# Expert places used again, PE's branch moved ahead of the last quad, and six projection units as single-pass products

## The chip, the cores and the metric

The kernel runs on one core of one Trainium2 chip. The metric is the device time of one execution in microseconds. Before the change it is 732.34 us, the median of three runs (731.94 to 733.83).

## The reference

One sequence of 256 tokens with 1024 channels goes through two layers, all in float32. Each layer is a mixer and a mixture of experts, each behind an RMS norm and with a residual add; a last norm follows. Layer 0's mixer is an mLSTM beside a short gated convolution. Layer 1's mixer is an S5 state-space model (input u) beside an HGRN2 gated recurrence (inputs q, f, i, g):

```python
def mixer_cd(xn, w_in, ...):
    proj = xn @ w_in
    u, q, fg, ig, og = jnp.split(proj, _offsets(CD_SIZES), axis=-1)
    y_s5 = s5_mixer(u, ...)
    log_f = jnp.logaddexp(jnp.log(lb), jnp.log1p(-lb) + jax.nn.log_sigmoid(heads(fg)))
    k = -jnp.expm1(log_f)
    o = hgrn2_chunkwise(heads(q), log_f, k, heads(ig))
    o = head_rmsnorm(o, out_norm) * jax.nn.silu(heads(og))
    return jnp.concatenate([y_s5, o], axis=-1) @ w_out
```

The experts (32 of them, each token takes 2 of one group of 8) compute `silu(x @ w_gate[e]) * (x @ w_up[e])` and then `@ w_down[e]`, weighted and added. All 32 experts' three matrices are read in both layers: 96 matrices of 1 MB a layer.

## The kernel before, in words

Every engine has one program, and semaphores order them. All weights come as units of 1 MB (128 partitions x 2048 float32). SyncE issues their loads in one fixed order; before each it waits until the place that the unit goes to is free, so whatever stands behind such a wait in its program is late too. The places are a ring of 12 slots (`ring`, semaphores `loaded` and `done`) and, in the expert stages, some tiles outside it that happen to be idle (`spare`: ET, GT, SIN, COS, XT, late, and high[0] to high[2], the upper end of the arena).

Stages in order: the input projection of layer 0 (14 units, one as plain float32 products and 13 as three single-pass products of high and low parts, line 1842), its mixer and output projection (4 units); the experts of layer 0; the input projection of layer 1 (10 units: u, f, q, i, g with two each; `plan1`, lines 1583, 1586 and 2005), with the S5 and HGRN2 work between the units; its output projection (4 units, three single-pass products); the experts of layer 1; the last norm.

**The expert stage** (`moe`). Eight quads of four experts. Unit m of a layer is expert 4i + r of quad i: m = 12i + r for gate, 12i + 4 + r for up, 12i + 8 + r for down. PE gathers the tokens, multiplies by gate and up (line 1676), transposes, multiplies by down (1697) and combines (1708). In the last quad (`last_down`) the down weights come in two halves, and PE does the first half of the columns while the second is under way; `keep_warm` issues products that nothing reads, so that PE does not idle. Before the change `plan_moe` gives a unit of `spare[layer]` its tile, once in a layer, and each other unit the next slot of the ring. So the 13th unit that goes to the ring waits for the first, and so on.

After the last quad each engine reads how many further quads there are (none, for these inputs) and branches over their code: PE at lines 1791 to 1793, DVE at 1276, ACT at 682.

**The mixer of layer 1.** The normalised rows XN are transposed by PE (1570) and scaled by DVE into XT (895). Then PE works through the units. A plain unit is 16 float32 products with 256 columns, shown as 32 records. Between its halves PE does S5 input products (`s5_in`, 1926), S5 output products (`s5_out`, 1942) and the HGRN2 level products (`level`, lines 1955 to 1971). ACT copies each unit's result (832 to 842). DVE's order is fixed: S5 groups 0 and 1 (`s5_states`, 1455 to 1466, `s5_products`, 1474 to 1483), the gates from f (1495, 1496), S5 group 2, the running sums of log f (1502), group 3 and the levels (`level_scale`, 1443, 1444; `level_copy`). GpSimd makes the levels' arguments (600, 601) and ACT their exponentials (802). One ring slot, `lent`, is on loan in this stage for two level buffers.

The same memory can be read as float32 (`ring`, `arena`) and as the type that a single-pass product takes (`ring_lo`, `hi_parts`, `mix_parts`). A split is x = high + low, with high the rounded copy (ACT) and low = x - high (DVE or GpSimd); a product is then high*high + high*low + low*high.

Of the kernel before, what the change touches and what calls it, by code (L numbers as in the profile page):

```python
# [7 lines left out]
F32 = mybir.dt.float32  # L8
# [57 lines left out]
def hybrid_trunk(nc, x, norm_mix, norm_ffn, norm_final, ab_w_in, ab_gate_bias, ab_head_norm,  # L66
# [5 lines left out]
    with ctx:  # L72
# [78 lines left out]
        class Carve:  # L151
# [3 lines left out]
            def __call__(self, *shape, dt=F32):  # L155
# [88 lines left out]
        place = late[:, 0:UNIT]  # L244
        spare = [{6: ETf, 8: GTf, 9: high[1], 10: high[2], 14: SINf, 16: COSf, 17: high[0], 18: XTf},
                 {6: ETf, 8: GTf, 9: high[2], 10: high[1], 12: place, 14: high[0], 16: SINf, 17: COSf, 18: XTf}]
# [15 lines left out]
        spare_in = {m: sem(f"spare_in{m}") for m in sorted({m for homes in spare for m in homes})}  # L262
        spare_n = {m: 0 for m in spare_in}
# [58 lines left out]
        split += [(s, n, h, h == 0 and m < 3) for m, (_, s, n) in enumerate(outs1) for h in range(2)]  # L322

# [90 lines left out]
        def _(sp):  # L414
            def load(dst, src, s, n):
                if n > 1:
                    sp.wait_ge(done[s], n - 1)
                sp.dma_start(dst, src).then_inc(loaded[s], 16)

# [7 lines left out]
            def free_spare(layer, m):  # L427

                home = spare[layer][m]
                if home is XTf:  # L430
                    sp.wait_ge(logit_psum, layer + 1)
                elif home is SINf or home is COSf or (layer == 0 and home is high[0]):
                    _, s, n = (outs0, outs1)[layer][-1]
                    sp.wait_ge(done[s], n)
                elif layer == 0 and home is GTf:
                    sp.wait_ge(bcast_psum, 2)
                elif layer == 0 and home is not ETf:
                    sp.wait_ge(conv_ready, NH)
                    if home is high[2]:
# [3 lines left out]
                elif home is ETf or home is GTf:  # L443
                    sp.wait_ge(y_psum, NH)
                elif home is high[2]:
# [4 lines left out]
            def experts(layer):  # L450
# [18 lines left out]
                for i in range(NQ):  # L469
                    for k in range(3):  # L470
                        for r in range(QE):
# [3 lines left out]
                            if used is None:  # L475
# [3 lines left out]
                            if layer == 1 and landed is loaded[lent] and n == lent_free + 1:  # L479
                                sp.wait_ge(lpsum, 8)  # L480
                            if i == NQ - 1 and k == 2:
# [1592 lines left out]
```

## Time and profile before

| what | us |
|---|---|
| median of the runs | 732.34 |
| the profiled execution | 735.27 |
| its span, first to last instruction | 733.5 |
| PE busy | 624.3 (85%) |
| DVE, ACT, GpSimd busy | 296.6, 164.4, 96.3 |
| mean granted TensorE clock | 0.944 |
| moved by DMA | 240.96 MB |

Times in the rows count from the first instruction. A row of the timeline has start, duration, engine, line, operation, tiles (out<-in), shape, number of records, and in brackets the engine's idle time before it with what ended it. An engine's name with a q is its sequencer, which waits, branches and issues DMAs. A row can join up to four or more issues of SyncE; its duration then includes the waits between them. A landing is the time from issue to the arrival of the data. In the stretches (windows) the clock column is the granted share of 2.4 GHz, and the last two columns are the busy share of the DMA engines and GB/s.

### The profile page before, as it was taken

The page shows a single profiled execution, that of the slowest core. Times are in us where ns is not written, and L with a number is a line of the kernel's source. Part 1 is how long each engine was busy: PE and PEld are TensorE (multiplying, and loading weights), DVE is VectorE, ACT ScalarE, POOL GpSimd, SP SyncE. Part 2 cuts the span into 40 slices and gives each one's busy share as a digit, 9 for nine tenths or more (in the row PEclk, how much of TensorE's full clock was granted, in tenths as well). Part 3 has the DMA queues.
Part 4 walks back from the last instruction along what each step waited for, and adds up shares of the span by engine and source line. Part 5 has one row for each costly group of instructions (what it writes and reads, how often), then busy time and mean ns, then how long its engine had stood idle before and what let it go on. Part 6 is the DMA issues. An engine that isn't in the chain of part 4 may idle for free.

```text
span 733.5 us, 13427 instructions
## 1 busy us (share of the span) xinstructions
PE 624.3 (85%) x5905; PEld 453.5 (62%) x5905; DVE 296.6 (40%) x699; ACT 164.4 (22%) x237; POOL 96.3 (13%) x65
## 2 busy tenths in 40 slices
PE   8999989999968696697599999999999596875884
PEld 6999987865534354355287887888655254442461
DVE  3702387681344244610309769766711010110103
ACT  4545334402200000021310222663000000000003
POOL 4786600000000000420000046000000000000000
PEclk9999999999998898989899999999999998989899
DMA  9989465889999999999993332489798999999992
GB/s 275 325 259 387 169 235 206 288 347 405 386 423 420 420 421 420 419 422 400 355 359 143 115 108 70 172 345 393 304 392 336 424 421 420 421 420 422 422 395 78
DMA packets 71384, 240.96 MB, mean 329 GB/s; under 512 B 15612, under 2 KB 40216, under 8 KB 47768
## 3 DMA queue, kind: packets, MB, share of 16 engines
q1 hardware_dynamic: 70168, 237.92, 83.7%
q10 hardware_dynamic: 1152, 2.11, 0.8%
q8 instruction: 50, 0.82, 0.5%
q14 instruction: 14, 0.11, 0.0%
HBM read 238.96 MB, written 1.05 MB: 327 GB/s over the span
## 4 chain that ended last, share of the span: by engine, by line
PE 49%; DMA 31%; DVE 13%; issue 2%; ACT 2%; SPq 2%; POOL 1%; ACTq 0%; DVEq 0%; POOLq 0%
DMA ring<-in_moe_w_up_dram 31%; PE pair L1676 11%; PE pair L1842 8%; PE pair L1583 5%; PE pair L1604 5%; PE pair L1697 3%; PE pair L1660 2%; PE bank L1604 2%; SPq L484 2%; PE pair L1708 2%; PE pair L1586 1%; PE pair L1558 1%; PE pair L1926 1%; PE pair L2005 1%; DVE XT L895 1%
## 5 line engine op out<-in xcount | busy, mean ns | idle before, releaser
L1676 PE MATMUL pair<-ring,arena 128*32 128x256 f32 x1872 | 137.2, 435 | 62.4 <-DMA ring<-in_moe_w_up_dram 44.7
L1676 PEld LDWEIGHTS pair<-ring,arena 128*32 128x32 f32 x1872 | 78.4, 124 | 117.1 <-issue 91.3
L1241 DVE TENSOR_TENSOR arena<-arena,pair 128x256 f32<-128x256 f32 x16 | 6.7, 421 | 237.8 <-PE pair L1676 237.7
L1697 PE MATMUL pair<-ring,arena 128*32 128x512 f32 x464 | 58.6, 595 | 8.5 <-DVE arena L1233 4.3
L1660 PEld LDWEIGHTS pair<-arena,XN 128*128 128x128 f32 x512 | 58.4, 192 | 6.9 <-issue 5.8
L1660 PE MATMUL pair<-arena,XN 128*128 128x128 f32 x512 | 61.4, 278 | 1.0 <-DVE arena L1215 1.0
L662 ACT ACTIVATE arena<-pair 128x512 f32<-128x512 f32 x16 | 9.6, 597 | 233.6 <-PE pair L1697 233.6
L1842 PE MATMUL pair<-hi_parts 128*128 128x256 f32 x208 | 60.1, 289 | 2.1 <-DVE arena L1377 2.1
L574 POOL TENSOR_TENSOR ring_lo<-ring,hi_parts 128x1024 fp32r<-128x1024 f32 x23 | 57.0, 2490 | 28.2 <-ACT hi_parts L729 27.9
L729 ACT ACTIVATE hi_parts<-ring 128x1024 fp32r<-128x1024 f32 x42 | 43.8, 1055 | 32.3 <-PE pair L1842 19.4
L1842 PEld LDWEIGHTS pair<-hi_parts 128*128 128x128 f32 x208 | 40.7, 195 | 2.7 <-DVE arena L1377 2.3
L1842 PE MATMUL pair<-XT_lo,hi_parts 128*128 128x256 f32 x144 | 41.4, 288 | 0.0
L1842 PE MATMUL pair<-hi_parts,ring_lo 128*128 128x256 f32 x144 | 41.4, 287 | 0.0
L1697 PEld LDWEIGHTS pair<-ring,arena 128*32 128x32 f32 x464 | 16.8, 109 | 34.7 <-issue 23.5
L1583 PE MATMUL pair<-XT,ring 128*128 128x256 f32 x160 | 38.0, 396 | 0.0
L1708 PE MATMUL pair<-arena 128*128 128x512 f32 x64 | 34.5, 621 | 3.3 <-ACT arena L666 1.7
L1233 DVE TENSOR_TENSOR arena<-pair,NW 128x512 f32<-128x512 f32 x32 | 21.9, 690 | 33.6 <-PE pair L1660 33.6
L660 ACT ACTIVATE arena<-pair 128x256 f32<-128x256 f32 x16 | 6.1, 383 | 126.4 <-PE pair L1676 126.4
L1583 PEld LDWEIGHTS pair<-XT,ring 128*128 128x128 f32 x160 | 31.0, 197 | 5.2 <-issue 0.4
L1708 PE MATMUL bank<-arena 128*128 128x512 f32 x64 | 32.7, 592 | 0.0
L577 POOL TENSOR_TENSOR COS<-iota,late 128x2048 f32<-128x2048 f32 x1 | 3.6, 3608 | 212.5 <-DVE chmask L1202 212.5
L1604 PE MATMUL pair<-hi_parts,mix_parts 128*128 128x512 f32 x80 | 27.5, 410 | 2.9 <-DVE ring_lo L934 2.9
(450 smaller groups left out, 1030.7 us busy)
## 6 DMA issues: line engine op xcount, KB each, us to landing
ring<-in_moe_w_gate_dram SPq DMA_DIRECT2D x61, 1024.0 KB, 16.8
ring<-in_moe_w_up_dram SPq DMA_DIRECT2D x56, 1024.0 KB, 18.4
ring<-in_moe_w_down_dram SPq DMA_DIRECT2D x50, 1024.0 KB, 18.6
ring<-in_ab_w_in_dram SPq DMA_DIRECT2D x14, 1024.0 KB, 11.2
ring<-in_cd_w_in_dram SPq DMA_DIRECT2D x10, 1024.0 KB, 12.3
ring<-in_moe_w_down_dram SPq DMA_DIRECT2D x16, 512.0 KB, 15.0
ring<-in_ab_w_out_dram SPq DMA_DIRECT2D x4, 1024.0 KB, 12.4
arena<-in_moe_w_down_dram SPq DMA_DIRECT2D x4, 1024.0 KB, 6.5
```

What stands on the lines that cost most here:

```text
L484: sp.dma_start(to, src(k, i * QE + r)).then_inc(landed, 16)
L574: pool.tensor_tensor(w_lo, w, w_hi.bitcast(F32), ALU.subtract).then_inc(lo_ready, 1)
L662: sc.activation(Y[:, 0:512], bank[0][:, :], ACT.Copy).then_inc(sems.of("y"), 1)
L729: sc.activation(w_hi, w, ACT.Copy).then_inc(hi_ready, 1)
L1233: v.tensor_tensor(XG[:, 4 * g:4 * g + 4, :], bank[g][:, :].rearrange("p (c t) -> p c t", t=P), NW[:, 2 * layer + 1, 4 * g:4 * g + 4].unsqu ...
L1583: ins = mm(ps[g], w[:, c, g * P:(g + 1) * P], XT[:, c, :], start=c == 0, stop=c == KC - 1)
L1604: ins = mm(bank[first + 2 * b + n][:, :], m, w[:, cut_n], start=start and k == 0 and j == 0, stop=stop and k == 1 and j == 2)
L1660: ins = mm(bank[c // 4][:, (c % 4) * P:(c % 4 + 1) * P], xc[:, b, c, :], S[:, b], start=b == 0, stop=b == NB - 1)
L1676: ins = mm((up_ps if k else gate_ps)[cols_of[r], :], XG[:, c, cols_of[r]], w[:, c, :], start=c == 0, stop=c == KC - 1)
L1697: ins = mm(bank[n][cols_of[r], :], HT[:, c, cols_of[r]], w[:, c, n * 512:(n + 1) * 512], start=c == 0, stop=c == 1)
L1708: ins = mm(bank[4 + 2 * b + n][:, :], Q[:, b], Y[:, n * 512:(n + 1) * 512], start=start, stop=stop)
L1842: ins = mm(ps[g], wt, xs, start=cx == 0 and m == 0, stop=cx == KC - 1 and m == 2)
```

## The change

The diff makes these edits.

1. Places outside the ring get a name and a pair of semaphores each. `plan_moe` keeps a queue of places in the order of their units; a unit takes the next place of the queue, passing over those that may not be used again (in layer 0 ET, GT, SIN, COS, which hold S5 tables by then; in layer 1 ET; XT not in the last four units). GpSimd's memset of `A` moves behind the last combine of layer 0, because `A` lies in these places.
2. In the last quad `keep_warm(WARM, bank[1])` ahead of the down product goes.
3. PE reads the number of further quads and branches after quad 6. The last quad stands twice in the program, once in each part of the branch.
4. f, q and i of layer 1's input projection (units 2 to 7 of `plan1`) become three single-pass products. ACT makes the high parts (`unit_split`) and XT's, DVE the low ones (`unit_low`). High parts lie in slots of the ring: two free ones, those of the u units once used, and again. Four slots are on loan now and XT's parts have two. SyncE's order of slots is changed to fit, with waits (`came_back`) ahead of the loads of glu, of the output units and of the first expert units; g's two units now go to the slots of f.

```diff
         def plan_moe(layer):
-            plan = []
+            plan, queue, first = [], [], set()
...
             for m in range(3 * E):
                 if m in spare[layer]:
-                    spare_n[m] += 1
-                    plan.append((spare[layer][m], spare_in[m], spare_n[m], None))
+                    at = home_next(spare[layer][m])
+                elif len(first) < SLOTS:
+                    at = ring_next()
+                    first.add(at[0])
                 else:
-                    s, n = take()
-                    plan.append((ring[:, s, :], loaded[s], n, done[s]))
+                    at = queue.pop(0)
+                    while at in homes and (at not in again_in[layer] or (at == "XT" and m >= 3 * E - QE)):
+                        at = queue.pop(0)
+                    if at in homes:
+                        at = home_next(at)
+                    else:
+                        assert at == turn[0]
+                        at = ring_next()
+                queue.append(at[0])
+                plan.append(at[1:])
...
-        lent = turn.pop(0)
-        lent_free = uses[lent]
+        plan1 = [(kind, half, *take()) for kind, half in mix1[0:8]]
+        slot1 = [s for _, _, s, _ in plan1]
+        lent, lent_hi, lent_x, lent_xlo = turn[0:4]
-        plan1 = [(kind, half, *take()) for kind, half in mix1]
+        hi_at = {2: lent, 3: lent_hi, 4: slot1[0], 5: slot1[1], 6: lent_hi, 7: slot1[0]}
+        returned = {lent_hi: plan1[6][2:], slot1[0]: plan1[7][2:], slot1[1]: plan1[5][2:],
+                    lent_x: plan1[7][2:], lent_xlo: plan1[7][2:]}
+        turn[:] = [slot1[2], slot1[3], lent_hi, slot1[0], slot1[4], slot1[1], slot1[5], lent_x, lent_xlo,
+                   slot1[6], slot1[7], lent]
+        plan1 += [(kind, half, *take()) for kind, half in mix1[8:]]
         glu_at = take()
         outs1 = [(pair, *take()) for pair in range(4)]
-        turn.insert(turn.index(plan1[9][2]), lent)
+        turn[4:8] = [slot1[2], lent, lent_hi, slot1[3]]
...
+            def came_back(s):
+                if lending[0] and s in waiting:
+                    used, n = waiting.pop(s)
+                    sp.wait_ge(done[used], n)
...
+            pool.wait_ge(main.of("acc_psum"), NB)
             pool.memset(A[:, :, :, :], 0.0).then_inc(a_zero, 1)
...
+            def unit_split(n):
+                _, _, s, use = plan1[n]
+                act.wait_ge(loaded[s], 16 * use)
+                if n < 4:
+                    act.wait_ge(done[hi_at[n]], free_lent[hi_at[n]])
+                else:
+                    last = n - 4 if n < 6 else n - 3
+                    act.wait_ge(done[plan1[last][2]], plan1[last][3])
+                sc.activation(ring_lo[:, hi_at[n], :], ring[:, s, :], ACT.Copy).then_inc(hi_ready, 1)
+            unit_split(2)
+            unit_split(3)
+            act.wait_ge(xt_ready, 12)
...
+            sc.activation(XT1_hi, XT[:, :, :], ACT.Copy).then_inc(xt_split, 1)
             for n, (kind, half, s, use) in enumerate(plan1):
+                if n in (1, 2):
+                    unit_split(3 + n)
+                if n in (4, 5):
+                    unit_split(2 + n)
...
+            def unit_low(n):
+                s = plan1[n][2]
+                dve.wait_ge(hi_ready, OUT1 + unit_count(n))
+                v.tensor_tensor(ring_lo[:, s, :], ring[:, s, :], ring_lo[:, hi_at[n], :].bitcast(F32), ALU.subtract)\
+                    .then_inc(lo_ready, 1)
+            unit_low(2)
+            dve.wait_ge(xt_split, 4)
+            v.tensor_tensor(XT1_lo, XT[:, :, :], XT1_hi.bitcast(F32), ALU.subtract).then_inc(xt_split, 1)
+            for n in (3, 4, 5):
+                unit_low(n)
...
             s5_products(0, s5_states(0))
             s5_products(1, s5_states(1))
+            unit_low(6)
             dve.wait_ge(copied1, 4)
...
             scanned = s5_states(2)
+            unit_low(7)
             dve.wait_ge(f_log, 1)
...
+            def project_split(ps, n, g):
+                s = plan1[n][2]
+                w_hi, w_lo = [ring_lo[:, i, :].rearrange("p (c n) -> p c n", c=KC) for i in (hi_at[n], s)]
+                if g == 0:
+                    pe.wait_ge(lo_ready, LATE + unit_count(n))
+                    pe.wait_ge(xt_split, 5)
+                for c in range(KC):
+                    for m, (w, xt) in enumerate(((w_hi, XT1_hi), (w_hi, XT1_lo), (w_lo, XT1_hi))):
...
                     pe.wait_ge(*main.count("ht", at))
-                    keep_warm(WARM, bank[1])
                     pe.wait_ge(left_in, 16 * QE * (layer + 1))
...
+                gather(main, n0)
+                for i in range(NQ - 1):
+                    quad(i)
+                pe.wait_ge(route_ready, layer + 1)
+                n_extra = pe.value_load(xid[0:1, XB:XB + 1], min_val=0, max_val=XB)
+                with pe.If(n_extra > 0):
+                    quad(NQ - 1)
+                    further_quads()
+                with pe.Else():
+                    quad(NQ - 1)
```

## Rows read from the trace of the kernel before

**Rows 1.** The page, chain that ended last, share by engine.
```profile
PE 49%; DMA 31%; DVE 13%; issue 2%; ACT 2%; SPq 2%; POOL 1%; ACTq 0%; DVEq 0%; POOLq 0%
```
**Rows 2.** Stretches: busy us (instructions) of PE, PEld, DVE, ACT, POOL; clock, DMA share, GB/s.
```profile
562.30:698.00 135.70, 99.94 (x924) 57.97 (x920) 16.31 (x43) 7.50 (x14) 0.00 (x0) 0.89 1.01 421
```
**Rows 3.** Timeline of SyncE, 158 to 190: units 24 to 27, 28 to 31, 32 to 35.
```profile
158.86 9.70 SPq L484 DMA_DIRECT2D ring<-in_moe_w_gate_dram  x4
175.41 3.83 SPq L484 DMA_DIRECT2D ring<-in_moe_w_up_dram  x4
187.41 2.17 SPq L484 DMA_DIRECT2D ring<-in_moe_w_down_dram  x4
```
**Rows 4.** DMA issues, KB and us to landing, of those at 168.23 and 187.41.
```profile
ring<-in_moe_w_gate_dram SPq DMA_DIRECT2D x1, 1024.0 KB, 10.7
...
ring<-in_moe_w_down_dram SPq DMA_DIRECT2D x1, 1024.0 KB, 7.3
```
**Rows 5.** Timeline of SyncE, 532 to 554: units 28 to 31, 32 to 35.
```profile
532.72 11.01 SPq L484 DMA_DIRECT2D ring<-in_moe_w_up_dram  x4
551.90 1.87 SPq L484 DMA_DIRECT2D ring<-in_moe_w_down_dram  x4
```
**Rows 6.** DMA issues, KB and us to landing, of those at 532.72 and 552.27.
```profile
ring<-in_moe_w_up_dram SPq DMA_DIRECT2D x1, 1024.0 KB, 10.5
...
ring<-in_moe_w_down_dram SPq DMA_DIRECT2D x1, 1024.0 KB, 10.0
```
**Rows 7.** Timeline of PE, 347 to 368.
```profile
347.12 2.05 PE L1558 MATMUL pair<-ones 128*128 128x128 f32 x16 [0.30 <-DVE arena L1246]
...
353.71 1.93 PE L1697 MATMUL pair<-ring,arena 128*32 128x512 f32 x16
...
364.19 3.68 PE L1570 MATMUL pair<-ident,XN 128*128 128x128 f32 x16 [5.71 <-issue]
```
**Rows 8.** DMA issues, to landing, of the last half units, at 341.18 and 707.19.
```profile
ring<-in_moe_w_down_dram SPq DMA_DIRECT2D x1, 512.0 KB, 11.4
...
ring<-in_moe_w_down_dram SPq DMA_DIRECT2D x1, 512.0 KB, 11.2
```
**Rows 9.** Timeline of PE, 720 to 723.
```profile
720.32 1.92 PE L1697 MATMUL pair<-ring,arena 128*32 128x512 f32 x16
```
**Rows 10.** Timeline of DVE, 359 to 361.
```profile
359.66 0.75 DVE L880 TENSOR_SCALAR XN<-H,rinv 128x1024 f32<-128x1024 f32 x1
```
**Rows 11.** Source line 1793: ns min/median/max, first and last start us.
```profile
L1793 PEldq COMPARE_BRANCH  x2: 3801/5238/6676, 357.5 to 723.8; - x2
```
**Rows 12.** Timeline of PE, 375 to 383.
```profile
375.16 7.07 PE L1583 MATMUL pair<-XT,ring 128*128 128x256 f32 x32
```
**Rows 13.** Stretches, source line 1842 alone: PE, PEld; clock, DMA share, GB/s.
```profile
22.00:62.50 40.50, 40.50 (x336) 40.33 (x336) 1.00 0.99 305
```
**Rows 14.** The page, costliest groups: busy us, mean ns | idle before.
```profile
L729 ACT ACTIVATE hi_parts<-ring 128x1024 fp32r<-128x1024 f32 x42 | 43.8, 1055 | 32.3 <-PE pair L1842 19.4
```
**Rows 15.** Timeline of DVE, 477 to 480.
```profile
477.92 1.23 DVE L1535 TENSOR_TENSOR arena<-arena,late 128x1024 f32<-128x1024 f32 x1
```
**Rows 16.** Timeline of DVE, 385 to 431.
```profile
385.46 0.69 DVE L1455 TENSOR_TENSOR XN<-pair,COS 128x512 f32<-128x512 f32 x1 [16.57 <-PE pair L1926]
...
430.19 0.69 DVE L1443 TENSOR_TENSOR arena<-arena 128x512 f32<-128x512 f32 x1 [6.31 <-ACT arena L802]
```
**Rows 17.** Stretches, DVE alone: DVE busy; clock, DMA share, GB/s.
```profile
385.46:423.88 38.42, 34.42 (x72) 0.96 0.33 120
```
**Rows 18.** Timeline of GpSimd, 424 to 426.
```profile
424.74 1.04 POOL L601 TENSOR_TENSOR arena<-arena 128x512 f32<-128x512 f32 x1
```
**Rows 19.** Timeline of PE, 441 to 446.
```profile
441.64 3.72 PE L1586 MATMUL pair<-ring,XT 128*128 128x256 f32 x16
```
**Rows 20.** Timeline of SyncE, 501 to 502.
```profile
501.25 0.33 SPq L484 DMA_DIRECT2D SIN<-in_moe_w_up_dram  x1
```
**Rows 21.** Stretches, all engines, as in rows 2.
```profile
361.60:368.40 6.80, 4.21 (x20) 4.22 (x21) 2.57 (x4) 0.00 (x0) 0.00 (x0) 0.50 1.09 353
```

More of the change, by code:

```diff
@@ L243, in hybrid_trunk @@
         XTf = XT[:, :, :].rearrange("p c t -> p (c t)")
[L244 to L246 removed]
+        homes = {"ET": ETf, "GT": GTf, "SIN": SINf, "COS": COSf, "XT": XTf, "high0": high[0], "high1": high[1],
+                 "high2": high[2], "late": late[:, 0:UNIT]}
+        spare = [{6: "ET", 8: "GT", 9: "high1", 10: "high2", 14: "SIN", 16: "COS", 17: "high0", 18: "XT"},
+                 {6: "ET", 8: "GT", 9: "high2", 10: "high1", 12: "late", 14: "high0", 16: "SIN", 17: "COS", 18: "XT"}]
+        again_in = [("high0", "high1", "high2", "XT"),
+                    ("GT", "SIN", "COS", "late", "high0", "high1", "high2", "XT")]
         squares = [t.rearrange("p a b -> p (a b)") for t in (XT[:, :, :], XN[:, :, :])]
@@ L429, in free_spare @@
                 home = spare[layer][m]
-                if home is XTf:
+                if home == "XT":
                     sp.wait_ge(logit_psum, layer + 1)
-                elif home is SINf or home is COSf or (layer == 0 and home is high[0]):
+                elif home in ("SIN", "COS") or (layer == 0 and home == "high0"):
                     _, s, n = (outs0, outs1)[layer][-1]
                     sp.wait_ge(done[s], n)
-                elif layer == 0 and home is GTf:
+                elif layer == 0 and home == "GT":
                     sp.wait_ge(bcast_psum, 2)
-                elif layer == 0 and home is not ETf:
+                elif layer == 0 and home != "ET":
                     sp.wait_ge(conv_ready, NH)
-                    if home is high[2]:
+                    if home == "high2":
                         sp.wait_ge(hT_psum, NB)
@@ L474, in experts @@
                             to, landed, n, used = experts_of[layer][i][k][r]
-                            if used is None:
+                            if (3 * i + k) * QE + r in spare[layer]:
                                 free_spare(layer, (3 * i + k) * QE + r)
@@ L533, in _ @@
             experts(0)
-            for unit in plan1:
+            for unit in plan1[0:8]:
+                in_unit(cd_in, first1, *unit)
+            lending[0] = True
+            for unit in plan1[8:]:
                 in_unit(cd_in, first1, *unit)
@@ L1588, in project @@
                 if 1 in halves:
+                    ins.then_inc(done[s], 1)
+            def project_split(ps, n, g):
[6 more added lines that the diff above has]
+                    for m, (w, xt) in enumerate(((w_hi, XT1_hi), (w_hi, XT1_lo), (w_lo, XT1_hi))):
+                        left, right = (w[:, c, g * P:(g + 1) * P], xt[:, c, :]) if n < 6 else \
+                            (xt[:, c, g * P:(g + 1) * P], w[:, c, :])
+                        ins = mm(ps[g], left, right, start=c == 0 and m == 0, stop=c == KC - 1 and m == 2)
+                if g == 1:
                     ins.then_inc(done[s], 1)
@@ L1766, in prepare, with quad @@
                         ins.then_inc(bct_psum, 1)
-                gather(main, n0)
-                for i in range(NQ):
+                def quad(i):
                     at = n0 + i
```

54 lines of the change are left out of this document (39 added, 15 removed).

## The prediction

> **What bounds the kernel now.** The views were read in this order: the chain that ended last, stretches of the span, SyncE's issues with their landings, and PE, DVE and GpSimd around the mixer of layer 1. The chain gives PE 49% and DMA 31% [rows 1], and both are averages over stages with different limits. Inside each expert stage the DMA is the limit: in 562 to 698 it is wholly busy at 421 GB/s while PE waits [rows 2]. A unit is 1,048,576 bytes, so 1.0486 MB / 421 GB/s = 2.49 us a unit, and 96 of them 239 us. No edit makes a unit cheaper. What can be had there is time in which the DMA had nothing to fetch. Everything between the two expert stages is a chain of PE, DVE and ACT, and each us of it moves layer 1 as a whole.
>
> **1. Expert places used again, layer 0.** Before, units 6 to 18 that lay outside the ring left their place unused for the rest of the layer; unit 27 had to wait for the tile of unit 11, 28 for 12, 31 for 19, 32 for 20. SyncE shows it: a group issued from 158.86 whose last (unit 27) goes out at 168.23, the next from 175.41, unit 32 at 187.41 [rows 3]. Unit 27 lands 10.7 us after its issue, at 178.9, and unit 32 7.3 us after, at 194.7 [rows 4]. Five units at 2.49 us would be 12.45 us, so unit 32 could land at 191.4: 3.3 us were lost. In the new order 16 places rotate (12 slots, high0 to high2, XT). Units 28 and 29 take the places of 10 and 11, free with unit 27's at 168.2; 30 to 32 those of 12, 13, 15 at 175.4; 33 to 35 those of 17 to 19, free by 178.9; unit 36 that of unit 20, at 187.4. At 178.9 eight units (28 to 35) are queued, 19.9 us of work, which reaches past 187.4 and then never ends: **3.3 us gained** (ends 0 and 4).
>
> **2. The same in layer 1.** Unit 28 goes out at 532.72, 31 at 543.40, 32 at 551.90 (the group of four starts there) [rows 5]. Unit 28 lands 10.5 us after issue, at 543.2; unit 33, issued at 552.27, 10.0 us after, at 562.3 [rows 6]. Five units are 12.45 us, so 562.3 could be 555.7: **6.6 us**, of which I take 6.5. The new order has 20 places (all but ET): 29 to 31 take those of 9, 10, 11 at 532.7, 32 to 35 those of 12 to 15 at 539.9, 36 to 39 those of 16 to 19 at 543.4. Eleven units behind unit 28 are 27.4 us, until 570.6, past the 551.9 at which unit 40's place comes free. Ends 0 (the places bring nothing) and 8. From there on both kernels are DMA-bound, so the gain stays to the end of the layer.
>
> **3. Eight warm-up products dropped ahead of the last down product.** They take 2.05 us in layer 0 [rows 7] (the same group stands in layer 1, at 713.72), right before the first half of the down product. The second half starts at 353.71, and cannot start before its weights: the last lands at 341.18 + 11.4 = 352.6 [rows 7, 8]. So layer 0 gains 353.7 - 352.6 = **1.1**. In layer 1 the weights land at 707.19 + 11.2 = 718.4 and the half starts at 720.32 [rows 8, 9]: **1.9**. Ends 0 each, and 2.05 each.
>
> **4. PE's branch ahead of the last quad.** After the last combine PE idles 5.71 us and starts the transposes of the next norm at 364.19 [rows 7], though the first half of XN is ready at 359.66 + 0.75 = 360.41 [rows 10]; the second half comes 0.94 us later, before PE is through with the first. In that gap stands PE's compare-and-branch, whose longer record is 6.68 us [rows 11]. Moved ahead of the last quad it lies in the wait for that quad's weights; if that cover were gone it would be back with up to 6.7. What is late next is XN: **3.75, taken as 3.7**. In layer 1 nothing of PE follows, so 0. The end of the Else part has a join whose price no row shows; ends 0 and 6.7 for it, and I take 0 because it jumps over nothing; so this step is between -3 and 5 (with the clock, below).
> The Trainium skill (Advanced Engine Details and Errata, Control Flow Timing) gives about 108 ns for a compare-and-branch. The record here is 6.68 us, so the trace decides; by the page the step would be worth 0.1 and the sum 13.6.
>
> **5. Six units as three single-pass products.** A unit takes 7.07 us on PE at full clock [rows 12]; the three-part form ran seven units (336 products) in 40.50 us, 0.1205 each [rows 13], so 48 are 5.79. That is 1.3 a unit, 7.7 for six. But the parts have to be made: per unit one ACT copy and one DVE subtraction of 2048 columns, and once the same for XT. ACT takes 1.055 for 1024 [rows 14]; with the slope below that I take 1.97 (ends 1.9, 2.1). DVE takes 1.23 for 1024 [rows 15], I take 2.3 (ends 2.2, 2.5).
> By the Trainium skill (VectorE: DVE Perf Modes, the section on the TRN2 errata) an fp32 tensor_tensor of N columns takes (N + 151) / 0.96 ns, an estimate of 2.29 for this one.
> Where they lie: ACT's first two splits start when f's units have landed and end before XT is done or 1 to 2 us after; XT's parts and DVE's units 2 to 4 lie beside PE's two u units (14 us of PE against 9.2 of DVE). Unit 5 does not: its high part goes into the slot of the second u unit, so ACT waits for that product. Before, u ended at 375.16 + 7.07 = 382.2 and the S5 chain on DVE began at 385.46 [rows 12, 16], 3.2 later. Now copy 0.6, split 2.0, subtraction 2.3: 4.9, that is 1.7 later. Then DVE has 34.4 us of work to the end of the third S5 group [rows 17], with 4.0 idle in it before (it waited for the copy of f1 and for PE). Now units 6 and 7 stand in this stretch, 4.6, and PE, faster, leaves no wait: 39.0 to 39.2. GpSimd finishes its first arguments at 424.74 + 1.04 = 425.8, 1.9 after DVE's end at 430.19 - 6.31 = 423.9 [rows 16, 18], and the exponential takes 1.1. Sum from the end of u: 4.9 + 39.2 + 1.9 + 1.1 = 47.1 to 47.3, against 430.19 - 382.2 = 47.9 before, where the second q unit on PE and its copy came last. **Gain 0.7**, not 7.7: DVE takes PE's place as what is late. After 430.19 the level chain runs mostly on DVE, and i's units, faster on PE, lie under it: 0. Ends of the whole step: -5 (three subtractions and two copies on that path at half again their price, plus one wait of 1) and +2.
> GpSimd's memset of A, 1.4 us, moves behind the end of layer 0 and lies beside PE's tail and u: 0.
> SyncE's new order: g waits for f's products, glu for the first i, and the four output units for the second i, with all expert loads behind them. That product ended at 441.64 + 3.72 = 445.4 [rows 19], and now earlier by about 7 of PE's own time. Before, the queue reached SIN at 501.25 [rows 20], which waits for the last output product in both. Four output units and sixteen expert units are 49.8 us, with 4.8 to start and one wait of some 5 for the head transposes: they fit, within about 3 us, and unit 21 waits for the first expert products in any case. **0**.
>
> **The sum.** 3.3 + 6.5 + 1.1 + 1.9 + 3.7 + 0.7 = 17.2 us. The profiled execution took 735.27 (span 733.5 and 1.8 around it), so 718.1; the median shown is 732.34, 2.9 lower, so **715.1**.
>
> **Rivals.**
> A. *The clock.* In 361.6 to 368.4 PE was granted 0.50, 1.2 GHz, after it had idled since 358.5 [rows 21]. With the idle time cut from 5.7 to 2 it may stay at 2.4 GHz: 1.3 more gained in the transposes and the first u. On the other side PE, now done early with i, idles twice for some 3 us between level products; if the clock falls there, half a g unit (3.7) doubles on the path. Against: each of those gaps is half the 5.71 of [rows 7]. Range of it -3.6 to +1.3.
> B. *The mixer becomes dearer than counted*: DVE, ACT or the clock take back 3 to 5 us. For: DVE has no spare time left from 382 to 424. Against: all its prices have rows. 720.
> C. *The join or the jump costs PE again what the branch did.* For: the record of 6.7 us. Against: nothing to jump over at the join. 3.7 back: 718.8. If the wait is not the branch at all (the page's price), the same time.
> D. *The places bring nothing*, as some other wait holds SyncE at units 28 to 32: 9.8 less, 724.9.
> E. *Slower.* Supply of layer 1: SyncE stands at the first output unit until the second i product, and the queue must then be caught up. Every us past the slack of about 3 before SIN, and the further 6 before unit 21 counts, costs one. It decides from where that product comes more than 26 us late; a wait in a circle of copies and splits would have to do it. 735 or more.
>
> **How the numbers follow.** This forecast with A's smaller half 0.68 (own range 711.5 to 718.5); B 0.15; C 0.08; D 0.05; E 0.02, and 0.02 for B and D together. The range 711 to 721.5 takes in A to C and leaves 0.1 below and above beside D and E. A measurement here tells 0.3%, 2.2 us, from no change. Faster 0.94, within 0.03, slower 0.03.
>
> **What would show it.** Step 1, 2: no hole in the landings after unit 27 in layer 0 and 28 in layer 1, the units from there 2.49 apart. 3: the second down half starts with the landing. 4: transposes follow XN at once, the branch stands in a DMA wait. 5: 0.12 a product in f, q, i; DVE without idle time from the S5 start to the third group; the level chain starting some 47 us after u's end. It is wrong if DVE's subtractions stand longer than 2.5, if PE waits at f, or if the layer 1 landings have new holes between 445 and 501.

## The result, and the profile after

The changed kernel took **724.9 us** (median, 723.5 to 725.1) against 733.1 of the kernel before beside it. The ratio is 0.9882, with a 95% interval of 0.9856 to 0.9908, so 6.7 to 10.6 us faster and about 8. Forecast were 17.2 us and a time of 715.1: the direction was right and the size twice too large.

The profiled execution took 725.07 with a span of 722.1, against 735.27 and 733.5 before. The spans differ by 11.4; the medians give 8.2, because the profiled execution of before was 2.2 us over its own median and because 1.8 us of it lie outside its span, against 3.0 after. The milestones, each read as start or landing in the two traces:

| milestone | before | after | ahead by | forecast |
|---|---|---|---|---|
| last expert half of layer 0 lands | 352.56 | 350.01 | 2.55 | 3.3 |
| transposes of the next norm start | 364.19 | 358.32 | 5.87 | 8.1 |
| u units end on PE | 382.2 | 374.8 | 7.4 | |
| level chain starts on DVE | 430.19 | 421.38 | 8.81 | 8.8 |
| GLU product, behind the level chain, starts | 464.71 | 458.29 | 6.42 | 8.8 |
| load of SIN issued | 501.25 | 494.82 | 6.43 | 8.8 |
| unit 33 of layer 1 lands | 562.28 | 549.49 | 12.8 | 15.3 |
| last half of layer 1 lands | 718.43 | 708.51 | 9.9 | 15.3 |
| end of the span | 733.5 | 722.1 | 11.4 | 17.2 |

Of the 8.81, 1.5 were chance: unit 20 of layer 0, which no edit touches, was issued 1.47 us sooner in this execution (153.94 against 155.41; in all the profiles here it lies between 152.5 and 155.4).

Between the last landing and the end of the span another 1.5 us came in, from a place that no step of the prediction names. PE's second half of down starts 1.9 us after its weights, as before, but the two writes of the output land sooner (DMA issues, before and then after):

```profile
out_dram<-XN ACTq DMA_DIRECT2D x2, 512.0 KB, 4.0
```
```profile
out_dram<-XN ACTq DMA_DIRECT2D x2, 512.0 KB, 2.7
```

The last of them took 3.1 to 4.2 us in the eight kernels here whose branch stands behind the last quad, and 2.65 to 2.67 us in the ten where it stands earlier. Before, a transfer of instructions (queue 8, 16 KB, 728.37 to 729.79) ran beside these writes, and after none did. That the branch's place makes the difference is shown by the ten and the eight; that this transfer is how, is not.

PE's timeline shows the three edits around the last quad (columns as in the rows of before):

```profile
331.42 6.37 PE L1782 MATMUL pair<-ring,arena 128*32 128x256 f32 x64 [4.54 <-issue]
337.72 3.84 PE L1649 MATMUL pair<-ones 128*128 128x128 f32 x32
...
351.51 0.62 PE L1803 MATMUL pair<-arena 128*32 128x512 f32 x1
...
358.32 2.06 PE L1661 MATMUL pair<-ident,XN 128*128 128x128 f32 x16 [2.04 <-DVE XN L956]
...
690.53 6.14 PE L1782 MATMUL pair<-ring,arena 128*32 128x256 f32 x64 [5.66 <-issue]
```

"Issue" is idle time in which the engine waits for nothing that the profile shows. That behind the last combine is gone: the transposes wait for DVE's XN, where [rows 7] had 5.71 of it. It now stands ahead of the gate of the last quad, and not beside a wait for weights: the idle time there is put down to issue. The gate, 3.66 us before, takes 6.37, and then 16 warm-up products (3.84) still come before up. The branch itself and the granted clock (source line, then stretches: gate, gate's end, warm-ups, gate of layer 1):

```profile
L1918 PEldq COMPARE_BRANCH  x2: 6243/6830/7417, 324.9 to 682.8; - x2
```
```profile
331.40:334.30 2.90, 2.88 (x28) 1.57 (x32) 0.00 (x0) 0.00 (x0) 0.00 (x0) 0.50 1.01 418
334.30:337.70 3.40, 3.40 (x40) 1.64 (x32) 0.00 (x0) 0.00 (x0) 0.00 (x0) 0.61 1.01 393
337.80:341.50 3.70, 3.70 (x35) 3.58 (x35) 0.00 (x0) 0.38 (x1) 0.00 (x0) 1.00 1.05 386
690.50:693.60 3.10, 3.07 (x32) 1.68 (x36) 0.00 (x0) 0.00 (x0) 0.00 (x0) 0.50 1.02 416
```

After the idle time PE works at 0.50, 1.2 GHz. The last up unit of layer 0 was issued at 311.72 and landed 27.1 us later, at 338.8 (DMA issues, to landing):

```profile
arena<-in_moe_w_up_dram SPq DMA_DIRECT2D x1, 1024.0 KB, 27.1
```

Up started at 341.49, so 2.7 us late (2.4 in layer 1), and the second half of down at 351.51, 1.5 us after its weights (350.01), where it was 1.2 us after them before.

In the mixer, PE's timeline again:

```profile
377.83 4.63 PE L1693 MATMUL pair<-ring_lo 128*128 128x256 f32 x24
...
430.98 1.15 PE L2076 MATMUL pair<-ring 128*64 128x64 f32 x16 [3.42 <-DVE ring L1533]
432.06 4.64 PE L1693 MATMUL pair<-ring_lo 128*128 128x256 f32 x24
...
457.60 0.19 PE L2086 MATMUL pair<-ring 128*32 128x32 f32 x1 [1.18 <-issue]
```

24 single-pass products take 3.13 at full clock, and 4.63 where the granted clock was 0.62 (377.8 to 382.3 and 432.1 to 436.6). The idle 3.42 is the one forecast between level products. The 1.18 at 457.60 is not: at this place PE waits for nothing that the profile shows. Before, no such row stood in the mixer. SyncE shows what is new at that time: the four output units, and the first expert units behind them, leave together. Before, they went out one by one from 377.25 on; of the two rows of before, the first has the last two output units, and the second the first four expert units, until 445.7 (after, then before):

```profile
436.77 2.25 SPq L457 DMA_DIRECT2D ring<-in_cd_w_out_dram  x4
439.11 1.90 SPq L535 DMA_DIRECT2D ring<-in_moe_w_gate_dram  x4
```
```profile
396.72 9.56 SPq L418 DMA_DIRECT2D ring<-in_cd_w_out_dram  x2
415.37 30.34 SPq L484 DMA_DIRECT2D ring<-in_moe_w_gate_dram  x4
```

### The profile page after: what moved, and what is told of

It reads as the page before. It is cut to its first block, busy times and chain, and to the rows that moved or that the text cites. A ratio compares the mean times of both kernels' runs of the same rounds, so it can differ in the third digit from the quotient of the medians.

```text
span 722.1 us, 13583 instructions
## 1 busy us (share of the span) xinstructions
PE 615.5 (85%) x5969; PEld 446.3 (62%) x5969; DVE 313.2 (43%) x706; ACT 177.4 (25%) x244; POOL 96.5 (13%) x65
## 4 chain that ended last, share of the span: by engine, by line
PE 40%; SPq 23%; DVE 18%; DMA 11%; issue 4%; ACT 2%; POOL 1%; DVEq 0%; POOLq 0%
SPq L535 23%; PE pair L1957 8%; DMA ring<-in_moe_w_gate_dram 7%; PE pair L1782 7%; PE pair L1710 5%; DMA ring<-in_moe_w_up_dram 4%; PE pair L1803 3%; PE pair L1766 3%; PE pair L1814 2%; PE bank L1710 2%; PE pair L1677 1%; DVE XN L1555 1%; PE pair L1649 1%; PE pair L2120 1%; DVE XT L971 1%
## 5 line engine op out<-in xcount | busy, mean ns | idle before, releaser
L1782 PE MATMUL pair<-ring,arena 128*32 128x256 f32 x1392 | 142.7, 447 | 40.6 <-DMA ring<-in_moe_w_up_dram 19.7
L1782 PEld LDWEIGHTS pair<-ring,arena 128*32 128x32 f32 x1392 | 73.2, 128 | 80.7 <-issue 64.7
L1782 PE MATMUL pair<-arena 128*32 128x256 f32 x304 | 70.0, 434 | 7.4 <-DMA ring<-in_moe_w_up_dram 6.6
L1693 PE MATMUL pair<-ring_lo 128*128 128x256 f32 x288 | 39.8, 300 | 0.0
L1782 PEld LDWEIGHTS pair<-arena 128*32 128x32 f32 x304 | 31.2, 124 | 12.5 <-issue 8.9
L1693 PEld LDWEIGHTS pair<-ring_lo 128*128 128x128 f32 x288 | 38.0, 206 | 1.2 <-issue 0.6
L1803 PE MATMUL pair<-arena 128*32 128x512 f32 x104 | 36.6, 595 | 1.0 <-DVE arena L1322 1.0
## 6 DMA issues: line engine op xcount, KB each, us to landing
ring<-in_ab_w_in_dram SPq DMA_DIRECT2D x14, 1024.0 KB, 11.8
ring<-in_cd_w_in_dram SPq DMA_DIRECT2D x10, 1024.0 KB, 12.4
```

Of the source, the lines that this page charges most:

```text
L1693: ins = mm(ps[g], left, right, start=c == 0 and m == 0, stop=c == KC - 1 and m == 2)
L1782: ins = mm((up_ps if k else gate_ps)[cols_of[r], :], XG[:, c, cols_of[r]], w[:, c, :], start=c == 0, stop=c == KC - 1)
L1803: ins = mm(bank[n][cols_of[r], :], HT[:, c, cols_of[r]], w[:, c, n * 512:(n + 1) * 512], start=c == 0, stop=c == 1)
```

## The experiments

All are compared with the kernel before on the same chip (medians 731.7 to 733.6). "Faster by" is the difference of medians, with the interval of the ratio times before in brackets.

**The parts alone.** The three groups of edits, one at a time: `places_only` (with the moved memset), `branch_only` (the branch ahead of the last quad, the 8 warm-ups gone), and `split_only`, the changed kernel with these two taken back:

```diff
-        again_in = [("high0", "high1", "high2", "XT"),
-                    ("GT", "SIN", "COS", "late", "high0", "high1", "high2", "XT")]
+        again_in = [(), ()]
...
-                for i in range(NQ - 1):
+                for i in range(NQ):
                     quad(i)
                 pe.wait_ge(route_ready, layer + 1)
                 n_extra = pe.value_load(xid[0:1, XB:XB + 1], min_val=0, max_val=XB)
                 with pe.If(n_extra > 0):
-                    quad(NQ - 1)
                     further_quads()
-                with pe.Else():
-                    quad(NQ - 1)
```

> The kernel before with the reused expert places alone (branch, warm-ups and second input projection as before; the memset of A waits for the last quad, as in the changed kernel). Forecast as in the prediction: 3.3 + 6.5 = 9.8 us faster, the terms of layer 0 and layer 1. Theory of holes: the weights come earlier (some 2.7 us in layer 0 by unit 31, 6.5 us in layer 1 by unit 33), but the 16 queues then have no slack left and show gaps of 2.9 to 3.2 us instead of 2.48 between landings, which give back 1.5 us in layer 0 and 2.7 us in layer 1, so 1.1 + 3.6 = 4.7 us faster. Rival (chance of the profiled execution): under 3 us, since the execution that was profiled before was itself 2.2 us over the median.

Faster by 7.5 (6.8 to 9.3). This lies between the forecast's 9.8 and the 4.7 of the holes, with both outside the interval; the rival of chance is out.

> The kernel before with TensorE's branch ahead of the last quad and the 8 warm-ups of last_down dropped, nothing else. Forecast as in the prediction: 1.1 + 1.9 + 3.7 = 6.7 us faster. Theory of the moved cost: the branch takes 6 to 7.5 us before the gate of quad 7, of which only 1.7 us were idle; the gate then runs at the 1.2 GHz clock (6.2 us instead of 3.7) and the 16 warm-up products behind it (3.8 us) still come before the up matrices, so these start some 2.5 to 3 us after their last weights landed, and the second half of down 1.5 to 2 us late in each layer: 4 to 5 us faster. Rival (hidden in the queue): the gate's delay also holds ring slots and with them the loads, under 3 us faster.

Faster by 4.4 (3.2 to 6.1), as the theory of the moved cost has it.

> The changed kernel with no place reused and the branch and warm-ups where they were, so in effect the kernel before with the six units of the second input projection as split single-pass products. Forecast as in the prediction: 0.7 us faster. Theory of the starved chain: TensorE saves 1.1 us per unit but VectorE is without idle time, the first level's scaling comes 3.4 us after TensorE asks for it, and one half unit runs at the 1.2 GHz clock: 0 to 1.7 us slower. Rival: if places and split are independent and the level chain's loss is an effect of the other edits, 0.7 to 2 us faster.

**Slower by 8.2** (6.5 to 10.2). None of the three theories had this. Its trace has three waits for issue in the level chain, 4.70 us in all:

```profile
460.08 0.62 PE L2083 MATMUL pair<-ring 128*32 128x32 f32 x47 [1.07 <-issue]
...
466.34 0.73 PE L2083 MATMUL pair<-ring 128*32 128x32 f32 x62 [1.37 <-issue]
...
469.92 0.45 PE L2093 MATMUL bank<-arena,ring 128*128 128x256 f32 x1 [2.26 <-issue]
```

From the end of u to the GLU product it needs 87.2 us, before 82.5. Its profiled execution (739.9) is 1.9 us under its median and that of before 2.2 over, so these two profiles show 4.6 of the 8.2.

**No warm-ups ahead of up.** `WARM if i == NQ - 1 else 0` becomes `0`.

> The changed kernel without the 16 warm-up products between the gate and up of the last quad, in both layers. Theory of the moved cost: up starts as its weights land (2.7 us sooner in layer 0, 2.4 us in layer 1), the second half of down follows its landing at once, 1.5 us gained in layer 0 and up to 1.9 us in layer 1, so 11 to 11.5 us faster than the kernel before instead of 8.2. Rival (clock): without the products TensorE's clock is at 1.2 GHz for up and down of the last quad, each 3.7 us stage takes over 6 us, and nothing is gained or up to 3 us lost against the changed kernel.

Faster by 4.3 (2.9 to 6.2), so 4 us slower than the change. The theory on up fell in layer 0: there the gate stops a second time for issue, the 115 products from there to the end of up take 8.55 us, and up ends at 344.0, against 345.2 in the change, whose weights landed 1.1 later:

```profile
329.72 1.92 PE L1782 MATMUL pair<-ring,arena 128*32 128x256 f32 x13 [4.20 <-issue]
335.46 1.93 PE L1782 MATMUL pair<-ring,arena 128*32 128x256 f32 x16 [3.81 <-issue]
```

In layer 1 it held: there the second half of down starts 0.1 us after its landing (711.72), and not 1.9. The rival on the clock comes nearer, as PE's granted clock was 0.78 from 335.5 to 344. The 4 us are not all the warm-ups', because this trace also has 4.48 us of issue idle in the level chain, where the change has 1.34. So the run shows that leaving them out did not make the kernel faster, and not what they are worth.

**A burst of loads without the split.** In the kernel before, one wait more:

```diff
             load(ring[:, s, :].rearrange("p (k n) -> p k n", k=4), glu, s, n)
+            sp.wait_ge(done[plan1[7][2]], plan1[7][3])
             for unit in outs1:
                 out_unit(cd_out, *unit)
```

> The kernel before, with one added wait: the four output units of the second mixer, and with them the first expert units of layer 1 behind them, are issued only when the last product of i is done, as the lent ring slots make it in the changed kernel. So eight loads go out in a burst at about 445 us instead of one by one from 382 us. Nothing else is changed, and the output units still land some 10 us before they are needed. Theory (the burst starves TensorE's own instruction supply): idle time put down to issue of 1 to 5 us appears in the chain of level products between 445 and 470 us, where the kernel before has none, and the kernel is 1 to 5 us slower. Rival (VectorE or the split itself is the cause): no such idle time, time within 0.5 us of before.

Slower by 3.3 (2.4 to 5.4), with 3.75 us of issue idle in the level chain, of which two rows of PE's timeline stand here:

```profile
460.64 0.33 PE L1972 MATMUL pair<-arena 128*32 128x32 f32 x15 [2.08 <-issue]
...
466.81 0.46 PE L1972 MATMUL pair<-arena 128*32 128x32 f32 x32 [1.22 <-issue]
```

The stretch from 445 to 467, this kernel and then before (PE busy is the first number after the length, DMA share the last but one):

```profile
445.00:467.00 22.00, 17.97 (x511) 14.28 (x511) 14.57 (x21) 11.33 (x14) 9.72 (x8) 1.00 1.00 400
```
```profile
445.00:467.00 22.00, 20.32 (x533) 16.54 (x532) 17.64 (x33) 12.04 (x15) 9.84 (x8) 1.00 0.37 120
```

Same products, same VectorE work, no split: the burst alone does it. PE's small level products run 128 in 1.4 us, and their instructions come through the DMA engines too, which are now at 1.00 instead of 0.37. The transfers of instructions stand in the trace (queue 8, 16 KB each). The longest wait, 458.57 to 460.64, lies across the end of the one that ran from 458.26 to 459.32 (DMA queues, 458.2 to 459.4):

```profile
q8 instruction: 1, 0.02, 5.5%
```

The three waits end 1.3 us after such a transfer has ended, and all 19 waits for issue in the level chains of the kernels here end 1.2 to 1.5 us after one. In these waits PE lacks instructions. Before, four such transfers stand between 445 and 467 too, and PE waits for none.

**Places and branch together, and the branch where it has cover.** `places_branch` has both without the split. In `pb_quad4` and `branch_only_quad4` the branch stands ahead of quad 4, whose waits for weights are followed by those of three more quads:

```diff
-                for i in range(NQ - 1):
+                for i in range(NQ - 4):
                     quad(i)
...
-                    quad(NQ - 1)
+                    for i in range(NQ - 4, NQ):
+                        quad(i)
```

(the last two in both arms).

> The kernel before with the reused places, the branch ahead of the last quad and without the 8 warm-ups: the whole change but for the split of the six units. Alone the two gave 7.5 us and 4.4 us. Theory (the split costs time): the two add up, about 12 us faster, so 721 to 722.5 us, some 3 to 4 us faster than the whole change; TensorE has no idle time put down to issue between 440 and 470 us. Rival (the two overlap in the queue and the split is worth its forecast 0.7 us): no faster than the whole change, 8 us or less.

Faster by 9.1 (7.0 to 10.3): not the sum of 12, and no different from the whole change, so the theory that the split costs the whole change 3 to 4 us fell. In the level chain 0.28 us of issue idle are left. Of the 2.8 us missing 2.0 are seen in the last quad of layer 1. There PE stops for issue twice, as it did in `branch_only`, and is the bound from there on; the second half of down starts 5.7 us after its weights landed (712.18 and 706.51), in `branch_only` 3.7. So weights that come sooner no longer help:

```profile
688.77 3.41 PE L1700 MATMUL pair<-ring,arena 128*32 128x256 f32 x29 [4.24 <-issue]
694.47 3.77 PE L1700 MATMUL pair<-ring,arena 128*32 128x256 f32 x35 [2.29 <-issue]
```

> As places_branch, but the branch stands ahead of quad 4 instead of the last. Theory of the moved cost: a jump of 5.5 to 7.5 us is taken up by the waits of some 7 us for weights in each middle quad, the gate of the last quad starts after its usual 1.7 to 2 us and at full clock, up starts when its last weights land, and the second half of down follows its landing: 1.5 us in each layer better than places_branch, 2 to 3.5 us in all. Rival (ring): the delay of one quad holds 12 units' release by 2 to 5 us, the queue of loads runs dry and the loss moves to the landings: same or slower than places_branch.

**Faster by 15.1** (12.4 to 16.2), 6 us better than ahead of the last quad, more than expected because `places_branch` had lost more there. It is also the sum of the two parts, 7.5 of `places_only` and 7.7 of `branch_only_quad4` below: with cover they add. The jump still costs its time, now at 241 us, and the last quad is undisturbed (each idle time ends with a landing):

```profile
241.19 0.60 PE L1700 MATMUL pair<-ring,arena 128*32 128x256 f32 x1 [4.44 <-issue]
...
329.07 5.35 PE L1700 MATMUL pair<-ring,arena 128*32 128x256 f32 x64 [2.48 <-DMA ring<-in_moe_w_gate_dram]
...
350.21 0.59 PE L1721 MATMUL pair<-arena 128*32 128x512 f32 x1 [0.61 <-DMA ring<-in_moe_w_down_dram]
```

> As branch_only (4.4 us faster than before), with the branch ahead of quad 4. Theory (the forecast's price of the branch and the warm-ups was right and only its cover was missing): 6.7 us faster than before. If the queue of loads loses by the delay of quad 4, less than 4.4 us; if the branch ahead of the last quad had cost more than the 2.3 us missing so far, 8 to 9 us.

Faster by 7.7 (4.6 to 8.6 by the ratio). The forecast's 6.7 lies inside, and 4.4 of `branch_only` just below. The intervals of these two overlap; the same move with the places beside it, 15.1 (12.4 to 16.2) against 9.1 (7.0 to 10.3), is clear.

**The norm_final load.** It moves behind the last expert half on SyncE's queue.

> As pb_quad4, with the 512 KB load of norm_final moved from ScalarE's queue in quad 1 of layer 1 to the end of SyncE's queue, behind the last expert half. Theory: in the changed kernel it held the landings up by 1.3 us around 550 us, since no gap in the queue was left to take it; behind the last half it lands 1.3 us after it and is needed some 9 us later, so 1.3 us faster than pb_quad4. Rival: the gap moves elsewhere in the queue, no difference beyond 0.5 us.

Faster by 15.4 (13.9 to 17.0), 0.3 from `pb_quad4`.

> As places_only, with the load of norm_final behind the last expert half on SyncE's queue. Theory (the missing part of layer 1's 6.5 us is this load, for which the full queue has no hole): 1.0 to 1.8 us faster than places_only, 8.5 to 9.3 us faster than before. Rival (the landings only shift): within 0.5 us of places_only.

Faster by 8.1 (6.5 to 9.9) against 7.5. In its trace the hole at unit 34 is gone and unit 34 lands 1.25 us sooner by that, but the timed runs don't tell the two apart. The rival stands.

**A jump with no loads in flight.** In the kernel before, SyncE waits for PE's first transposes behind the branch before it loads the second input projection (`sp.wait_ge(xt_psum, 4 * 2 + 1)`).

> The kernel before, except that the loads of the second input projection are issued only when TensorE has started the transposes behind its branch of layer 0, so no weights are in flight during that jump. The kernel as a whole gets slower (the mixer waits for its first unit); only the duration of the branch instruction is of interest. In all profiles so far it took 5.6 to 7.4 us with weight loads running and 3.4 to 3.8 us at the end of the kernel with none. Theory (the jump fetches instructions through the queues that the weights fill): about 3.8 us here too. Rival (length or place of the jump, the one at the end is another jump): 5.6 to 6.7 us as before.

The branch took **3.63** (longer record) where it took 6.68 [rows 11], and PE then waits for DVE alone. The kernel as a whole was slower, as intended (739.0 us in its only run). The source line, then PE's timeline:

```profile
L1794 PEldq COMPARE_BRANCH  x2: 3364/3496/3629, 357.6 to 728.4; - x2
```
```profile
361.27 2.48 PE L1571 MATMUL pair<-ident,XN 128*128 128x128 f32 x16 [2.57 <-DVE XN L881]
```

Its DMA queues (packets, MB, share) in 357.6 to 358.6, then 358.6 to 359.8:

```profile
q14 instruction: 1, 0.01, 2.7%
...
q8 instruction: 1, 0.02, 5.9%
```

The same queues in the kernel before, in 357.5 to 361.4 and 361.4 to 362.7:

```profile
q1 hardware_dynamic: 1338, 1.34, 108.9%
q14 instruction: 2, 0.02, 1.2%
...
q1 hardware_dynamic: 437, 0.44, 102.6%
q8 instruction: 1, 0.02, 5.8%
```

Queue 8 fetches instructions in pieces of 16 KB. The fetch behind the jump starts 1.0 us after it with no loads, and 4.0 us after it with loads in the queues (jumps at 357.58 and 357.45); it takes 1.1 and 1.2 us. Over all kernels here it starts 3.1 to 4.0 us after the 27 jumps under weight loads and 0.9 to 1.5 us after the 9 without.

**The branch and the burst in the changed kernel.** `after_quad4` is the change with the branch ahead of quad 4; `after_quad4_hold` adds `sp.wait_ge(lpsum, 8)` ahead of the experts of layer 1, so that four loads leave at 437 and not eight; `after_quad4_hold_fin` also moves norm_final. `split_hold` is `split_only` with that wait.

> The changed kernel with TensorE's branch ahead of quad 4 instead of the last. Theory: as without the split units, where this was worth 6 us (724.0 to 718.0 us), it gains 2 to 6 us: less in layer 1, where the change lost 1.9 us and not 5.6 us behind the branch; the burst of eight loads still costs 1 to 5 us in the level chain, so 720 to 723 us, slower than the 718 us without the split. Rival (the split is worth its forecast): 717 us.

Faster by 10.8 (8.8 to 12.8), at 721.0, as the first theory had it.

> As after_quad4, with the first expert units of layer 1 issued only when TensorE has done 8 of the level products, so the burst at 437 us is four loads (10 us) and not eight. Theory of the burst: the idle time put down to issue between 450 and 470 us goes, level chain and output projection start 1 to 4 us sooner, 1 to 4 us faster than after_quad4; the expert units still land long before the router is done. Rival (VectorE bounds the chain, the idle time only moves): within 1 us of after_quad4.

Faster by 13.0 (10.2 to 14.4). The idle time for issue ahead of the last level product (1.18 in `after_quad4`) is gone (stretch 440 to 458, `after_quad4`, then with the wait):

```profile
440.00:458.00 18.00, 15.52 (x434) 12.97 (x433) 11.86 (x19) 10.73 (x14) 7.13 (x6) 1.00 1.02 418
```
```profile
440.00:458.00 18.00, 16.68 (x441) 14.08 (x440) 13.27 (x26) 10.84 (x14) 7.23 (x6) 1.00 0.58 219
```

The two intervals overlap, so the 2.2 us between the medians are likely and not settled by this pair.

> As after_quad4_hold, with the load of norm_final at the end of SyncE's queue. From the two kernels without the split (landings 1.0 to 1.8 us shorter, medians 0.3 us apart): 0.3 to 1.3 us faster than after_quad4_hold. Rival: no difference.

Faster by 12.8 (11.8 to 15.2): no difference from the one before.

> As split_only (8.2 us slower than before), with the first expert units of layer 1 held until eight level products are done, so the burst is four loads and not eight. Theory of the burst: the 4.7 us of issue idle in the level chain shrinks to under 0.5 us; 3.5 to 5 us faster than split_only, so 3 to 5 us slower than before. Rival (the split itself costs it all, by VectorE): within 1.5 us of split_only. Rival (the split's own forecast): 0.7 us faster than before.

Slower by 1.8 (0.9 to 3.4), 6.4 us better than `split_only`; issue idle in the level chain 1.77 instead of 4.70. This pair is far apart and settles it: most of the split's loss is the burst. It is still 1.8 us slower instead of 0.7 faster, with 1.77 us of waits for issue left, so what the split itself costs or gains is not separated.

**Which layer.** `places_layer1` reuses places in layer 1 alone.

> As places_only (7.5 us faster than before), with the reuse in layer 1 alone. The forecast's terms: 6.5 us for layer 1, 3.3 us for layer 0. By the landings of places_only layer 1 gave 5.0 us and layer 0 1.1 to 1.8 us: 5 to 6 us faster than before, so 1.5 to 2.5 us of places_only belong to layer 0. Rival: the forecast's 6.5 us in full and 1 us for layer 0.

Faster by 5.5 (3.4 to 7.3), so by the medians 2.0 of the 7.5 are layer 0's; the two intervals overlap.

The best version is the kernel without the split, with the branch ahead of quad 4: 718.0 us, and 717.7 with norm_final moved, 7 us better than the whole change. `after_quad4_hold`, the change with the same branch and four loads held, is at 718.7 and not clearly apart from it.

## Why the prediction was wrong

**Steps 1 and 2, the places: the mechanism right, the size somewhat large.** Forecast 3.3 + 6.5 = 9.8; measured 7.5 in all, 5.5 of it in layer 1. The hole at unit 33 closed in full: it landed 12.8 us ahead with SIN 6.4 ahead, so 6.4 gained. Its row (issued 533.86, landed 549.49):

```profile
ring<-in_moe_w_down_dram SPq DMA_DIRECT2D x1, 1024.0 KB, 15.6
```

"From there on both kernels are DMA-bound, so the gain stays" did not hold in full: 54 landings from unit 33 on took 136.9 us after (2.54 each) and 134.2 before (2.49). Most of the difference is two holes. One, of 1.25 us, is the norm_final load; before, it landed at 560.72, inside the stretch that the prediction counted as the hole. The other, of 1.2 us at 646.66, is not explained.

**Steps 3 and 4, warm-ups and branch: price right, cover missing.** The step that failed is "Moved ahead of the last quad it lies in the wait for that quad's weights". PE's long waits stand ahead of up in the middle quads; ahead of the last gate there were 1.7 and 1.3 us before (1.2 to 2.8 in the other kernels without the branch there), and everything behind that gate is tight. Step 3's 3.0 us went with it: in the change the second half of down still starts 1.5 and 1.9 us after its weights, in `pb_quad4` 0.1 us after them in both layers. So of 6.7 us the place chosen gave 4.4, and with cover 7.7 (4.6 to 8.6). The prediction had put the price of a missing cover at up to 6.7 and gave it no chance of its own; its rival C comes nearest, at half its size. Rival A's better half came true at the transposes (2.06 against 3.68); the clock also fell where A had not looked, at both last gates, and behind the 3.42 it fell for one half of i and not, as A had it, of g. "In layer 1 nothing of PE follows, so 0" missed to the other side: the output's writes gave 1.5 us there.

**Step 5, the split: its working right, its sum wrong.** From u's end to the level chain 46.6 us passed, forecast 47.1 to 47.3 (its own addends make 46.9 to 47.1), and DVE was the bound as said. The failing term is the last one, SyncE's new order, set to 0 because the loads "fit": the question asked was whether they came in time, not what eight loads at once do to the engine that is busy then. Alone the split costs 8.2 us, and 6.4 of it went when four of the eight loads were held back. In the whole change the level chain gave back 2.4 of 8.8 us (table): 1.3 of them are waits for issue, the rest stands beside waits for DVE and a lower clock.

**The total.** 724.9 is rival D's number by accident; D's cause is ruled out by `places_only`. What happened is nearest to B (the mixer gives back) with part of C, at sizes that B and C had together and that the range, counting them one at a time, left out.

**What stays open.** The parts don't add: alone they give 7.5, 4.4 and -8.2, together 8.2. Without the split the first two give 9.1, and most of the shortfall was seen above. But why the split costs 8.2 us alone and some 1 us beside the others (some 4 us where the branch stands ahead of quad 4) is not explained: the burst is the same and the waits for issue are 4.70 us in one profile and 1.34 in the other. Each of them follows a late transfer of instructions; nothing here shows why these come later in one kernel than in the other.

## What to carry to other kernels

A moved wait or branch needs cover that is measured at its new place: the idle row right ahead of the instruction, not the engine's idle time in the stage. A load order is also a traffic pattern; a burst that lands in time can still starve an engine of instructions where these are short and many. When a closed hole leaves a queue full, expect the small holes that it used to hide to take part of the gain back (here 2.7 us of 12.8 in one layer).

## What was not expected of the hardware

- A taken branch of PE over a long body took 5.6 to 7.4 us with weight loads running (27 records in 17 profiles) and 3.4 to 3.8 with none (9 records: 8 at the end of a kernel and the first one of `jump_quiet`). The Trainium skill (Advanced Engine Details and Errata, Control Flow Timing) gives about 108 ns for a compare-and-branch; no jump here was near it. The Trainium skill (Runtime: NRT & Kernel Launch, Instruction fetch mechanics) says that a taken branch to outside the pages already fetched has to wait for a 16 KiB page by DMA; the fetch on queue 8 behind each jump agrees, and this rule, weighed in the prediction, would have put a transfer through the DMA engines that the loads keep busy on the moved branch.
- After the jump PE can stop again: 2.1 to 2.4 us in layer 1 of six kernels (after 29 products of the gate in `branch_only` and `places_branch`), 3.8 us after 13 products in layer 0 of `after_warm0`. Each of these stops ends 1.4 to 1.6 us after a transfer on queue 8 has ended.
- 128 level products with their weight loads are 256 instructions, run in 1.37 us. In this stretch, with the DMA engines at a share of 1.0, PE stood 1.3 to 4.7 us for issue; in the kernel before, at 0.37, not at all.
- A VectorE subtraction of 2048 columns took 2.27 to 2.29 us, in agreement with the 2.29 worked out from the Trainium skill (VectorE: DVE Perf Modes, the section on the TRN2 errata).
